# Sums over partitions as two rounded products instead of a whole one

## The chip, the cores and the metric

The kernel runs on the 8 cores of one Trainium2 chip; every core computes its own part of the output and nothing is exchanged between them. The metric is the device time of the slowest core in microseconds (us). Before the change it is 673.41 us, the median of 3 runs (672.42 to 673.72).

## The reference, cut to what matters

One layer of a transformer trunk over 2048 tokens of 1024 features: an RMSNorm, one input projection, two kinds of attention side by side (8 heads with forget gates, 8 heads with a latent of 128 for keys and values), an output projection, a squared-ReLU network, a last RMSNorm. What the change touches are the means of squares in the norms:

```python
def _rmsnorm(x, g):
    xf = x.astype(jnp.float32)
    y = xf * lax.rsqrt(jnp.mean(xf * xf, axis=-1, keepdims=True) + EPS)
    return (y * g.astype(jnp.float32)).astype(x.dtype)
```

It is used on the input x (over 1024 features), on the query latent (256) and on the key-value latent (128).

## The kernel before, in words

The kernel has four stages. Only the first, `project`, is changed. It computes, for all 2048 tokens, the keys, the latent, a rotary key with the gates ("misc") and the values of the first kind of attention, and for the core's own 256 tokens the queries. The tokens go in 9 blocks of 256: block 0 is the core's own tokens, blocks 1 to 8 are all tokens. Features lie on the partitions, in 8 chunks of 128, and tokens along the free axis, so a mean over features is a sum over partitions: a product with a 128x128 matrix of ones.

Each large product is made from two rounded parts (`fp32r`, high and low) of each operand as three rounded products (`product`, L241). ScalarE rounds a block of x to its high part (`high`, L386) and squares it (L390), VectorE subtracts to get the low part (`low`, L516), and GpSimd adds the squares over the eight chunks (`add_squares`, L345): three adds of 128x512 into `lanes`, and a last one of 128x256 into `total`. The sums over partitions (`over_partitions`, L761) take whole float32 operands: `sums(n)` takes total of block n, `latent_sums(n)` takes the squares of block n's latent (`lat_sq`, made by ScalarE in `latent_square`, L423).

The order of the work is written out by hand on each engine, and semaphores tie the engines together; every engine runs its instructions in that order. On TensorE block n is: lm_part (the latent and misc), sums(n), four key products in two halves, two value products, latent_sums(n). Exceptions: in block 2 sums(2), latent_sums(1) and the two sums of the query latent stand together between the halves of the keys; sums(8) stands between the values of block 7; latent_sums(8) stands between the halves of the keys of block 8.

VectorE in block n: the low parts of block n + 1 (L516), the norm of block n's tokens (`variance` L549, `inverse` L557 to L560, `by_token` L567), `read_latent(n)` (L581 to L589, with the latent's values that ScalarE squares), `rotary_key(n)` (eight instructions, L595 to L604), `read_keys(n)` (L613), the gates' running sums (L660 to L666), the norm of the latent (L549, L557 to L560, L643 to L646). Block 1 is different: read_latent(1), low parts of block 2, the keys, the queries (L636, L638), then rotary_key(1). In block 8 the gates' sums of block 7 stand ahead of read_latent(8), and rotary_key(8) is followed by one half of the keys and the latent's variance.

GpSimd: add_squares(n), then for n of at least 2 the low parts of the keys of block n - 1 (`low_keys`, L366). ScalarE: high and square of the next block, the first guesses of the inverse roots (L415, L417), latent_square(n), the gates (L455), the keys' high parts (L437), the values out of PSUM (L256).

Of the kernel before, what the change touches and what calls it, by code (L numbers as in the profile page):

```python
# [23 lines left out]
F32 = mybir.dt.float32  # L24
F32R = mybir.dt.float32r
BF16 = mybir.dt.bfloat16
ALU = mybir.AluOpType
ACT = mybir.ActivationFunctionType
# [3 lines left out]
P = 128  # L32
# [11 lines left out]
BT = 256  # L44
# [94 lines left out]
LAST = BLOCKS - 1  # L139


def project(nc, memory, signals, block, io, keep, feat, v_dram, aug, fixed):

    sb, sem = makers(nc, memory, signals, "p")
# [29 lines left out]
    lanes, total, var, dev = (sums_home[:, cols(i, 2), :] for i in range(4))  # L174
    rstd, rstd_t = sb("rstd", [P, 2, BT]), sb("rstd_t", [P, BLOCKS, 2])
    steps = sb("steps", [P, 4, BT])
    rough, kr_a, kr_b = (steps[:, i, :] for i in range(1, 4))
    lat_raw, lat_sq = sb("lat_raw", [P, 2, BT]), sb("lat_sq", [P, 2, BT])
    lat_n = sb("lat_n", [P, BT])

    ql_raw = keep["absorb_raw"][:, :, :].rearrange("p a b -> p (a b)").rearrange("p (i c) -> p i c", i=2)
# [7 lines left out]
    ones, junk = keep["ones"], raw_rest[:, 2 * W_HEADS + 4 * BT:2 * W_HEADS + 4 * BT + P]  # L189
# [4 lines left out]
    q_ps, lat_sum_ps, rope_ps = banks[5:8], banks[6], (banks[5], banks[7])  # L194
# [5 lines left out]
    x_high, x_ready, squared, summed = sem("x_high"), sem("x_ready"), sem("squared"), sem("summed")  # L200
    w_high, w_ready = sem("w_high"), sem("w_ready")
    plain_done, plain_high = sem("plain_done"), sem("plain_high")
    nq, ql_n = sums_home[:, 0:4, :], sb("ql_n", [P, 2, OWN])
    q_chunk_done, k_done, lm_done, v_done = sem("q_chunk_done"), sem("k_done"), sem("lm_done"), sem("v_done")
    sums_done, lat_sums_done, q_sums_done = sem("sums_done"), sem("lat_sums_done"), sem("q_sums_done")
    var_done, log_done, guess_done = sem("var_done"), sem("log_done"), sem("guess_done")
    rstd_t_done, lm_read, k_read, v_read, q_read = (sem("rstd_t_done"), sem("lm_read"), sem("k_read"),
# [2 lines left out]
    lat_in, lat_squared, q_lat_in, q_lat_squared = (sem("lat_in"), sem("lat_squared"), sem("q_lat_in"),  # L210
                                                   sem("q_lat_squared"))
# [130 lines left out]
    @block.gpsimd  # L342
    def _(pool):
        def add(out, a, b):
            return nc.gpsimd.tensor_tensor(out, a, b, ALU.add)  # L345

        def add_squares(n):

            first = QTR * n
            pool.wait_ge(squared, first + 2)  # L350
            if n > 0:
                pool.wait_ge(summed, first)
            add(lanes[:, :, :], square[:, 0], square[:, 1]).then_inc(summed, 1)
            for q in range(2, QTR):
                pool.wait_ge(squared, first + q + 1)
                pool.wait_ge(summed, first + q - 1)
                add(lanes[:, :, :], lanes[:, :, :], square[:, q % 2]).then_inc(summed, 1)
            pool.wait_ge(summed, first + QTR - 1)
            if n >= 2:

                pool.wait_ge(sums_done, n - 1)
            add(total[:, n % 2, :], lanes[:, 0, :], lanes[:, 1, :]).then_inc(summed, 1)

        def low_keys(n, b):
            pool.wait_ge(k_high, 2 * (n - 1) + b + 1)
            nc.gpsimd.tensor_tensor(k_stage[:, b, 1].bitcast(F32R), k_stage[:, b, 1], k_stage[:, b, 0],  # L366
                                    ALU.subtract).then_inc(k_low, 1)

        for n in range(BLOCKS):
            add_squares(n)  # L370
            if n >= 2:
                for b in range(2):
                    low_keys(n - 1, b)
        for b in range(2):
            low_keys(LAST, b)

    @block.scalar
    def _(act):
# [39 lines left out]

        def latent_square(n):
            act.wait_ge(lat_in, n)  # L420
            if n > 2:
                act.wait_ge(lat_sums_done, n - 2)
            nc.scalar.activation(lat_sq[:, n % 2, :], lat_raw[:, n % 2, :], ACT.Square).then_inc(lat_squared, 1)  # L423

        def read_values(n, t):
# [79 lines left out]
    @block.vector  # L505
    def _(dve):
        link = Chain(dve, dve_step)
        nc.vector.memset(ones[:, :], 1.0)
        nc.vector.memset(carry[:, :], 0.0)
        nc.vector.memset(wk_hi[:, :, W_KEYS:COL_MISC + MISC_LO].bitcast(F32), 0.0)  # L510
        nc.vector.memset(keep["krs"][3 * ROPE:P, :].bitcast(F32), 1.0).then_inc(consts_set, 1)
# [63 lines left out]
        def read_latent(n):  # L575

            r = rstd[:, n % 2, :]
            dve.wait_ge(lm_done, n)
            if n > 2:
                dve.wait_ge(lat_squared, n - 2)  # L580
            nc.vector.tensor_copy(low_misc[0:MISC, :], lm_ps[MISC_LO:MISC_LO + MISC, 1, :])  # L581
            nc.vector.tensor_tensor(lat_raw[:, n % 2, :], lm_ps[:, 0, :], r, ALU.mult).then_inc(lat_in, 1)
            dve.wait_ge(lat_in, n)
            if n > 2:
                dve.wait_ge(gate_log, n - 2)
            both = misc[0:MISC, n % 2, :]
            nc.vector.tensor_tensor(both, lm_ps[0:MISC, 1, :], low_misc[0:MISC, :], ALU.add).then_inc(lm_read, 1)
            dve.wait_ge(lm_read, n)
            nc.vector.tensor_tensor(both, both, r[0:MISC], ALU.mult).then_inc(gate_in, 1)  # L589
            dve.wait_ge(gate_in, n)  # L590

        def rotary_key(n):
            krs, tok = keep["krs"], cols(n - 1, BT)
            swapped = low_misc[2 * ROPE:3 * ROPE, :]
            link(nc.vector.stream_shuffle(swapped, misc[0:ROPE, n % 2, :], HALVES_SWAPPED))  # L595
            dve.wait_ge(trig_landed[n % 2], 32 * ((n + 1) // 2))
            nc.vector.tensor_tensor(kr_a[0:ROPE, :], misc[0:ROPE, n % 2, :], trig[0:ROPE, n % 2, :], ALU.mult)
            op = nc.vector.tensor_tensor(kr_b[0:ROPE, :], swapped, trig[2 * ROPE:3 * ROPE, n % 2, :], ALU.mult)
            op.then_inc(rotated, 1)
            dve.wait_ge(rotated, n)  # L600
            link(nc.vector.tensor_tensor(kr_a[0:ROPE, :], kr_a[0:ROPE, :], kr_b[0:ROPE, :], ALU.add))
            link(nc.vector.tensor_copy(krs[0:ROPE, tok], kr_a[0:ROPE, :]))
            nc.vector.tensor_copy(krs[2 * ROPE:3 * ROPE, tok], krs[0:ROPE, tok].bitcast(F32))
            link(nc.vector.tensor_tensor(krs[ROPE:2 * ROPE, tok], kr_a[0:ROPE, :], krs[0:ROPE, tok].bitcast(F32),  # L604
                                         ALU.subtract))

        def read_keys(n, b):
            dve.wait_ge(k_done, 2 * (n - 1) + b + 1)
            if n > 1:
                dve.wait_ge(k_stored[b], 32 * (n - 1))  # L610
            else:
                dve.wait_ge(w_ready, COUNT_X)
            nc.vector.tensor_tensor(k_stage[:, b, 1], k_ps[b][:, :, :], wide(rstd[:, n % 2, :], 2),  # L613
                                    ALU.mult).then_inc(k_read, 1)
# [75 lines left out]
            read_keys(1, b)  # L690
        read_queries()
        rotary_key(1)

        def norm_tokens(n):
            variance(("x", n))
# [8 lines left out]
        for n in range(2, LAST):  # L704
            for q in range(QTR):
                low(n + 1, q)
            norm_tokens(n)
            read_latent(n)
            rotary_key(n)
            for b in range(2):  # L710
                read_keys(n, b)
            if n == 2:
                variance(("lat", 1))
                variance(("q", 0))
                inverse(("lat", 1), lat_n[:, :])
                norm_latent(1)
                inverse(("q", 0), lat_n[:, :])
                norm_query()
            gate_sums(n - 1)
            if n + 1 == LAST:  # L720
                norm_tokens(LAST)
            variance(("lat", n))
            inverse(("lat", n), lat_n[:, :])
            norm_latent(n)
        gate_sums(LAST - 1)
        read_latent(LAST)
        rotary_key(LAST)
        read_keys(LAST, 0)
        variance(("lat", LAST))
        gate_sums(LAST)  # L730
# [8 lines left out]
    def _(pe):  # L739
# [19 lines left out]
        def over_partitions(out, parts):  # L759
            for i, part in enumerate(parts):  # L760
                op = nc.tensor.matmul(out, ones[:, :], part, start=i == 0, stop=i == len(parts) - 1)  # L761
            return op

        def sums(n):
            pe.wait_ge(summed, QTR * (n + 1))
            if n < 2:

                if n == 1:
                    pe.wait_ge(var_done, ORDER["x", 0] + 1)
                out = v_ps[1][:, n, :]  # L770
            else:

                if n == 2:
                    pe.wait_ge(q_read, 4)
                else:
                    pe.wait_ge(var_done, ORDER["x", n - 1] + 1)
                out = sum_ps[:, 0, :]
            over_partitions(out, [total[:, n % 2, :]]).then_inc(sums_done, 1)

        def latent_sums(n):  # L780
            pe.wait_ge(lat_squared, n)

            if n > 1:
                pe.wait_ge(var_done, ORDER["lat" if n > 2 else "q", n - 1 if n > 2 else 0] + 1)
            over_partitions(lat_sum_ps[:, 0, :], [lat_sq[:, n % 2, :]]).then_inc(lat_sums_done, 1)

        pe.wait_ge(consts_set, 1)

# [1473 lines left out]
```

## Time and profile before

| | |
|---|---|
| median of 3 runs | 673.41 us |
| profiled execution | 673.71 us |
| span of its slowest core (core 6) | 671.9 us |
| spans of the eight cores | 667.6 to 671.9 us |
| PE busy | 646.3 us (96%) |
| VectorE (DVE) busy | 481.9 us (72%) |
| ScalarE (ACT) busy | 318.7 us (47%) |
| GpSimd (POOL) busy | 101.7 us (15%) |

The profile is of one execution, on the slowest core if nothing else is said; times in it count from the first instruction of that core. PE is TensorE's products; they are pipelined, and their recorded lengths overlap, so the distance between two starts, or the length of their piece in the chain, tells what one costs, not its recorded length. The chain of waits goes back from the last instruction to what released it, step by step. A line number is a line of the kernel.

### The profile page before, as it was taken

To read this page: it belongs to the slowest core of one execution; us is meant where nothing else is said; L and a number is where in the kernel's file an instruction comes from. 1 tells how busy PE (TensorE), PEld (TensorE's weight loads), DVE (VectorE), ACT (ScalarE), POOL (GpSimd) and SP (SyncE) were. 2 spreads that over 40 slices of the span, in tenths; PEclk is the share of its full clock that TensorE was granted. 3 is DMA by queue.
4 is the path that set the end of the run, shared out by engine and by line. 5 is a ranking of instruction groups with operands and counts; after the bars stand their busy time and mean duration, and the time that the engine had idled before them with its cause. 6 is when DMAs were issued, how large, how long until landed. Compare 5 with 4: busy or idle time off the path is not lost.

```text
span 671.9 us, 10570 instructions; the slowest of 8 cores (667.6 to 671.9 us)
## 1 busy us (share of the span) xinstructions
PE 646.3 (96%) x4022; PEld 563.1 (84%) x4022; DVE 481.9 (72%) x885; ACT 318.7 (47%) x519; POOL 101.7 (15%) x75
## 2 busy tenths in 40 slices
PE   4899999999999999999999999999999999999995
PEld 4788988989899898788888867678799999999994
DVE  5589988868686796788888687678666555555554
ACT  5555455455443563554434334324464444444443
POOL 2144313513333105710000011000000000000000
PEclk9999999999999999999999999999899999999998
DMA  7784522522423319654562132105466565556631
GB/s 197 200 232 130 162 84 80 161 84 80 112 95 103 111 22 218 146 111 100 122 137 55 36 122 77 50 1 150 144 184 217 186 188 188 187 188 189 188 95 62
DMA packets 71219, 87.22 MB, mean 130 GB/s; under 512 B 37368, under 2 KB 55736, under 8 KB 70520
## 3 DMA queue, kind: packets, MB, share of 16 engines
q1 hardware_dynamic: 70881, 86.03, 45.1%
q8 instruction: 32, 0.52, 0.3%
q10 hardware_dynamic: 288, 0.52, 0.2%
q14 instruction: 18, 0.15, 0.1%
HBM read 72.77 MB, written 13.80 MB: 129 GB/s over the span
## 4 chain that ended last, share of the span: by engine, by line
PE 88%; DVE 6%; DMA 4%; ACT 1%; issue 1%; SPq 0%; DVEq 0%; ACTq 0%
PE psum L2016 30%; PE psum L241 29%; PE psum L1663 5%; PE psum L1677 5%; PE psum L1388 4%; DMA p_raw_rest<-w_kv 2%; PE psum L1317 2%; PE psum L1361 2%; PE psum L1363 2%; PE psum L1318 2%; DMA p_raw_rest<-w_q 2%; PE psum L1309 1%; PE psum L761 1%; DVE f_part_max L1238 1%; PE psum L751 1%; PE psum L749 1%
## 5 line engine op out<-in xcount | busy, mean ns | idle before, releaser
L241 PE MATMUL psum<-k_work_hi,p_wk_hi 128*128 128x256 f32 x320 | 93.0, 291 | 4.0 <-DVE p_wk_lo L531 4.0
L241 PE MATMUL psum<-k_work_lo,p_wk_hi 128*128 128x256 f32 x320 | 90.4, 282 | 0.0
L241 PE MATMUL psum<-k_work_hi,p_wk_lo 128*128 128x256 f32 x320 | 90.2, 282 | 0.0
L1892 DVE TENSOR_TENSOR c_w_lo<-k_w_raw,c_w_hi 128x1024 fp32r<-128x1024 f32 x48 | 58.5, 1222 | 31.8 <-ACT c_w_hi L1802 31.8
L241 PEld LDWEIGHTS psum<-k_work_hi,p_wk_hi 128*128 128x128 f32 x320 | 61.0, 191 | 5.6 <-DVE p_wk_lo L531 5.0
L241 PEld LDWEIGHTS psum<-k_work_lo,p_wk_hi 128*128 128x128 f32 x320 | 60.8, 190 | 0.6
L241 PEld LDWEIGHTS psum<-k_work_hi,p_wk_lo 128*128 128x128 f32 x320 | 60.7, 190 | 0.0
L241 PE MATMUL psum<-k_value_hi,k_work_lo 128*128 128x512 f32 x128 | 50.9, 398 | 0.0
L241 PE MATMUL psum<-k_value_hi,k_work_hi 128*128 128x512 f32 x128 | 50.9, 398 | 0.0
L2016 PE MATMUL psum<-k_work_hi,c_w_hi 128*128 128x256 f32 x176 | 50.1, 284 | 0.5 <-DVE k_work_lo L1897 0.5
L1802 ACT ACTIVATE c_w_hi<-k_w_raw 128x1024 fp32r<-128x1024 f32 x48 | 49.0, 1046 | 2.5 <-DMA k_w_raw<-w_ff 1.3
L2016 PE MATMUL psum<-k_work_lo,c_w_hi 128*128 128x256 f32 x176 | 49.9, 284 | 0.0
L2016 PE MATMUL psum<-k_work_hi,c_w_lo 128*128 128x256 f32 x176 | 49.9, 284 | 0.0
L516 DVE TENSOR_TENSOR k_work_lo<-k_work_raw,k_work_hi 128x512 fp32r<-128x512 f32 x36 | 40.1, 1158 | 5.8 <-ACT k_work_hi L386 5.5
L1814 ACT ACTIVATE c_relu<-psum 128x256 f32<-128x256 f32 x32 | 12.2, 382 | 67.1 <-PE psum L2016 67.1
L1548 ACT ACTIVATE m_e_full<-psum 128x512 f32<-128x512 f32 (+5 forms) x48 | 21.6, 484 | 39.6 <-PE psum L1663 24.7
L1596 DVE TENSOR_TENSOR k_work_raw<-k_work_raw,m_e_full 128x512 f32<-128x512 f32 (+5 forms) x48 | 27.7, 604 | 15.2 <-ACT m_e_full L1548 14.6
L1892 DVE TENSOR_TENSOR k_w_first_lo<-k_w_raw,k_w_first_hi 128x1024 fp32r<-128x1024 f32 x22 | 26.8, 1221 | 14.9 <-ACT k_w_first_hi L1802 14.9
L1677 PE MATMUL psum<-m_e_full,k_latt 128*128 128x512 f32 (+5 forms) x96 | 36.7, 494 | 0.1
L1663 PE MATMUL psum<-k_value_hi,k_lat_hi 128*128 128x512 f32 (+5 forms) x96 | 36.1, 457 | 0.0
L366 POOL TENSOR_TENSOR k_latt<-k_latt 128x512 fp32r<-128x512 f32 x16 | 22.6, 1428 | 86.9 <-ACT k_latt L437 86.9
L1165 ACT ACTIVATE k_work_raw<-psum 128x1024 f32<-128x1024 f32 (+1 forms) x16 | 14.7, 917 | 43.7 <-DVE psum L1277 43.7
(273 smaller groups left out, 1864.1 us busy)
## 6 DMA issues: line engine op xcount, KB each, us to landing
k_w_raw<-w_ff SPq DMA_DIRECT2D x64, 512.0 KB, 4.5
k_work_raw<-x_t SPq DMA_DIRECT2D x32, 256.0 KB, 3.2
feat<-k_latt SPq DMA_DIRECT2D x32, 256.0 KB, 2.6
v_dram<-p_raw_rest SPq DMA_DIRECT2D x16, 256.0 KB, 3.0
k_w_raw<-w_o SPq DMA_DIRECT2D x8, 512.0 KB, 5.6
p_raw_rest<-w_kv SPq DMA_DIRECT2D x5, 596.0 KB, 6.6
p_wk_hi<-feat SPq DMA_DIRECT2D x4, 512.0 KB
p_wk_lo<-feat SPq DMA_DIRECT2D x4, 512.0 KB, 6.5
```

The lines of the kernel that those rows point to most:

```text
L241: op = nc.tensor.matmul(out, w[i], a[j], start=start and k == 0, stop=stop and k == 2, skip_group_check=shared)
L366: nc.gpsimd.tensor_tensor(k_stage[:, b, 1].bitcast(F32R), k_stage[:, b, 1], k_stage[:, b, 0], ALU.subtract).then_inc(k_low, 1)
L516: nc.vector.tensor_tensor(act_lo[:, n % 2, cols(q, XC), :], x_sb[:, q, :, :], hi, ALU.subtract).then_inc(x_ready, 1)
L1165: nc.scalar.activation(e_full[i % E_SLOTS][:, :, seen], src, ACT.Exp).then_inc(exped, 1)
L1388: last = nc.tensor.matmul(o_ps[0:HD + ONES, s, lo:OWN], value_tile(s, j), e_full[i % E_SLOTS][:, b, lo:], start=j == 0, stop=j == KT - 1)
L1548: last = nc.scalar.activation(e_full[:, i % SLOTS, bank, used], s_ps[:, (i + 1) % 2, bank, used], ACT.Exp)
L1596: last = nc.vector.tensor_tensor(total, total, part, ALU.add)
L1663: last = nc.tensor.matmul(out, w, a, start=k == 0, stop=k == 3 and not masked)
L1677: last = nc.tensor.matmul(out, turned[:, j, :], heads(e_full[:, i % SLOTS, bank, 0:GROUP * (P - lo)]), start=j == 0, stop=j == (t + 1) * P ...
L1802: nc.scalar.activation(w_hi[i % RING], raw[:, i % RAW, :], ACT.Copy).then_inc(w_high, 1)
L1892: nc.vector.tensor_tensor(w_lo[i % RING], raw[:, i % RAW, :], w_hi[i % RING].bitcast(F32), ALU.subtract).then_inc(w_ready, 1)
L2016: op = nc.tensor.matmul(out, w[i], a[j], start=start and k == 0, stop=stop and k == 2)
```

## The change

The sums n = 2 to 8 of x and all sums of the key-value latent become two rounded products that accumulate, of a rounded part and of what the rounding left. GpSimd makes both parts of total with two more instructions, and the parts have one buffer, so total(n) now waits for sums(n - 1) and not for sums(n - 2). ScalarE squares the latent a second time into the rounded part, and latent_square(n) waits for latent_sums(n - 1). VectorE subtracts (`low_square`), behind rotary_key(n), and latent_sums(n) waits for that. The ones are rounded once at the start. The sums of blocks 0 and 1 and of the query latent stay whole.

```diff
@@ add_squares, GpSimd
-            if n >= 2:
-
-                pool.wait_ge(sums_done, n - 1)
-            add(total[:, n % 2, :], lanes[:, 0, :], lanes[:, 1, :]).then_inc(summed, 1)
+            if n < 2:
+                add(total[:, n % 2, :], lanes[:, 0, :], lanes[:, 1, :]).then_inc(summed, 1)
+                return
+            pool.wait_ge(sums_done, n)
+            add(total[:, n % 2, :], lanes[:, 0, :], lanes[:, 1, :])
+            add(total_halves[:, 0, :], lanes[:, 0, :], lanes[:, 1, :]).then_inc(total_step, 1)
+            pool.wait_ge(total_step, n - 1)
+            nc.gpsimd.tensor_tensor(total_halves[:, 1, :], total[:, n % 2, :], total_halves[:, 0, :].bitcast(F32),
+                                    ALU.subtract).then_inc(summed, 1)
@@ latent_square, ScalarE
-            if n > 2:
-                act.wait_ge(lat_sums_done, n - 2)
+            if n > 1:
+                act.wait_ge(lat_sums_done, n - 1)
+            nc.scalar.activation(lat_sq_halves[:, 0, :], lat_raw[:, n % 2, :], ACT.Square)
             nc.scalar.activation(lat_sq[:, n % 2, :], lat_raw[:, n % 2, :], ACT.Square).then_inc(lat_squared, 1)
@@ VectorE
-        nc.vector.memset(ones[:, :], 1.0)
+        link(nc.vector.memset(ones[:, :], 1.0))
+        link(nc.vector.tensor_copy(ones[:, :].bitcast(F32R), ones[:, :]))
...
+        def low_square(n):
+            dve.wait_ge(lat_squared, n)
+            nc.vector.tensor_tensor(lat_sq_halves[:, 1, :], lat_sq[:, n % 2, :], lat_sq_halves[:, 0, :].bitcast(F32),
+                                    ALU.subtract).then_inc(lat_sq_split, 1)
...
         rotary_key(1)
+        low_square(1)
...
             rotary_key(n)
+            low_square(n)
             for b in range(2):
                 read_keys(n, b)
...
         rotary_key(LAST)
+        low_square(LAST)
         read_keys(LAST, 0)
@@ TensorE
+        def rounded_over_partitions(out, halves):
+            nc.tensor.matmul(out, ones[:, :].bitcast(F32R), halves[:, 0, :], start=True, stop=False)
+            return nc.tensor.matmul(out, ones[:, :].bitcast(F32R), halves[:, 1, :], start=False, stop=True)
...
-            over_partitions(out, [total[:, n % 2, :]]).then_inc(sums_done, 1)
+            if n < 2:
+                over_partitions(out, [total[:, n % 2, :]]).then_inc(sums_done, 1)
+            else:
+                rounded_over_partitions(out, total_halves).then_inc(sums_done, 1)
...
         def latent_sums(n):
-            pe.wait_ge(lat_squared, n)
+            pe.wait_ge(lat_sq_split, n)
...
-            over_partitions(lat_sum_ps[:, 0, :], [lat_sq[:, n % 2, :]]).then_inc(lat_sums_done, 1)
+            rounded_over_partitions(lat_sum_ps[:, 0, :], lat_sq_halves).then_inc(lat_sums_done, 1)
```

## Rows read from the trace of the kernel before

**Rows 1.** The page: the chain of waits, shares of the span by engine

```profile
PE 88%; DVE 6%; DMA 4%; ACT 1%; issue 1%; SPq 0%; DVEq 0%; ACTq 0%
```

**Rows 2.** PE's waits, 0 to 270 us: for what, us in total, times, longest

```profile
PE psum L241 <- DVE k_lat_lo L531: 9.4, 1, 9.4
PE psum L241 <- DVE p_wk_lo L531: 4.0, 2, 3.1
```

**Rows 3.** The chain in order of time: start, us on the chain, what

```profile
92.14 0.43 PE psum L761 x2
92.57 2.82 PE psum L241 x24
```

**Rows 4.** PE in order of time: start, recorded length, operation, operands (two answers)

```profile
73.40 0.59 PE L761 MATMUL psum<-p_sums_home,k_ones 128*128 128x256 f32 x2
73.83 0.59 PE L761 MATMUL psum<-p_lat_sq,k_ones 128*128 128x256 f32 x2
...
226.58 0.59 PE L761 MATMUL psum<-p_sums_home,k_ones 128*128 128x256 f32 x2
...
232.62 0.59 PE L761 MATMUL psum<-p_lat_sq,k_ones 128*128 128x256 f32 x2
...
243.40 0.59 PE L761 MATMUL psum<-p_lat_sq,k_ones 128*128 128x256 f32 x2
```

**Rows 5.** VectorE in order of time, 61 to 78 us; in brackets its idle time

```profile
61.42 2.32 DVE L516 TENSOR_TENSOR k_work_lo<-k_work_raw,k_work_hi 128x512 fp32r<-128x512 f32 x3
...
70.48 0.41 DVE L598 TENSOR_TENSOR p_steps<-p_low_misc,p_trig 32x256 f32<-32x256 f32 x1
...
71.38 1.27 DVE L602 CAST k_krs<-p_steps 32x256 fp32r<-32x256 f32 x1
...
74.09 0.92 DVE L604 TENSOR_TENSOR k_krs<-p_steps,k_krs 32x256 fp32r<-32x256 f32 x1
75.04 2.50 DVE L516 TENSOR_TENSOR k_work_lo<-k_work_raw,k_work_hi 128x512 fp32r<-128x512 f32 x4
```

**Rows 6.** GpSimd in order of time: total(2), adds of block 3, total(3), total(8)

```profile
61.18 0.80 POOL L345 TENSOR_TENSOR p_sums_home<-p_sums_home 128x256 f32<-128x256 f32 x1
...
70.94 2.99 POOL L345 TENSOR_TENSOR p_sums_home<-p_sums_home,p_square 128x512 f32<-128x512 f32 x2 [0.74 <-ACT p_square L390]
74.00 0.72 POOL L345 TENSOR_TENSOR p_sums_home<-p_sums_home 128x256 f32<-128x256 f32 x1
...
214.41 1.07 POOL L345 TENSOR_TENSOR p_sums_home<-p_sums_home 128x256 f32<-128x256 f32 x1
```

**Rows 7.** VectorE in order of time, blocks 7 and 8

```profile
204.84 0.43 DVE L549 TENSOR_SCALAR p_sums_home<-psum 128x256 f32<-128x256 f32 x1 [4.25 <-PE psum L761]
...
222.85 0.41 DVE L604 TENSOR_TENSOR k_krs<-p_steps,k_krs 32x256 fp32r<-32x256 f32 x1
...
233.32 0.43 DVE L549 TENSOR_SCALAR p_sums_home<-psum 128x256 f32<-128x256 f32 x1 [0.89 <-PE psum L761]
...
244.19 0.42 DVE L604 TENSOR_TENSOR k_krs<-p_steps,k_krs 32x256 fp32r<-32x256 f32 x1
```

**Rows 8.** PE after idle time, cores 6, 1, 5; stretches of cores 6, 1, 5

```profile
32.76 0.58 PE L241 MATMUL psum<-k_work_hi,p_wk_hi 128*128 128x256 f32 x1 [3.06 <-DVE p_wk_lo L531]
...
30.73 0.49 PE L241 MATMUL psum<-k_work_hi,p_wk_hi 128*128 128x256 f32 x1 [2.11 <-DVE p_wk_lo L531]
...
32.31 0.39 PE L241 MATMUL psum<-k_work_hi,p_wk_hi 128*128 128x256 f32 x1 [3.19 <-DVE p_wk_lo L531]
...
32.00:34.00 2.00, 1.24 (x6) 1.24 (x7) 2.00 (x4) 2.00 (x5) 0.45 (x1) 0.56 0.27 37
34.00:36.00 2.00, 2.00 (x12) 2.00 (x12) 2.00 (x4) 1.56 (x4) 1.48 (x1) 0.59 0.84 241
...
32.00:34.00 2.00, 2.00 (x11) 2.00 (x10) 2.00 (x3) 1.92 (x4) 1.68 (x1) 0.50 0.82 236
...
32.00:34.00 2.00, 1.69 (x14) 1.69 (x15) 2.00 (x5) 2.00 (x5) 0.85 (x1) 1.00 0.21 17
```

The stretches' columns: length, busy time and instructions of PE, PE's weight loads, VectorE, ScalarE and GpSimd, PE's granted clock as a share of 2.4 GHz, the busy share of the DMA engines, GB/s.

More of the change, by code:

```diff
@@ L178, in project @@
     lat_raw, lat_sq = sb("lat_raw", [P, 2, BT]), sb("lat_sq", [P, 2, BT])
+    total_halves, lat_sq_halves = sb("total_halves", [P, 2, BT], F32R), sb("lat_sq_halves", [P, 2, BT], F32R)
     lat_n = sb("lat_n", [P, BT])
@@ L204, in project @@
     q_chunk_done, k_done, lm_done, v_done = sem("q_chunk_done"), sem("k_done"), sem("lm_done"), sem("v_done")
+    total_step, lat_sq_split = sem("total_step"), sem("lat_sq_split")
     sums_done, lat_sums_done, q_sums_done = sem("sums_done"), sem("lat_sums_done"), sem("q_sums_done")
```

## The prediction

> **What bounds the kernel now.** I read the chain of waits first: TensorE (PE) holds 88% of it [rows 1]. Then PE's waits up to 270 us, the stretch that holds everything the change touches: two groups, together 13.4 us, all before 46 us and all for weights [rows 2]. From 46 to about 269 us PE never waits, so what is taken from PE there comes off the end one for one, and a wait put there comes onto it one for one. The reader is to see in [rows 3] what a sum costs and in [rows 4] when PE issues the sums that matter; [rows 5 to 7] show when the two other engines would have their operands ready; [rows 8] show what an idle PE has cost besides.
>
> **What is removed: PE time.** A whole product of 128x256 with ones is recorded as two instructions and holds the chain for 0.43 us; 24 rounded products of the same shape hold it for 2.82 us, 0.1175 us each [rows 3]. Two rounded products instead of a whole one: 0.43 - 0.235 = 0.195 us less. sums(n) for n = 2 to 8 is 7 of them, latent_sums(n) for n = 1 to 8 is 8: 15 x 0.195 = 2.9 us. PE's order is unchanged, and the chip runs rounded and whole products one behind the other now without a gap [rows 4], so I add nothing for the change of kind. Bounds: 0 (two rounded ones as dear as a whole one) to 2.9 us.
>
> **What is added beside PE.** ScalarE: 8 more squares of 256 columns. They start when the latent's values are there, and low_square comes some ten VectorE instructions later; PE waits for ScalarE nowhere in this stretch [rows 2]. VectorE: one cast of the ones at the start, under 0.5 us, hidden because PE waits 9.4 us for its first weights [rows 2]; and 8 low_square, of the form and size of L604, 0.41 us free [rows 7]. GpSimd: in 7 blocks two more adds of 128x256, of 0.72 to 1.07 us as now [rows 6]. The new wait before total(n), for sums(n - 1), binds nothing: total(3) starts at 74.00 us and sums(2) is issued at 73.40 and shortened; behind it stand the low keys, which come later anyhow. The sums themselves have room: total(8) now ends at 215.48 [rows 6], two adds make it about 217.6, and sums(8) is issued after 226 us.
>
> **What is added on PE: two waits.** latent_sums(n) no longer waits for ScalarE's square but for low_square(n), which VectorE does behind the whole of rotary_key(n). In blocks 2 to 7 there is room: rotary_key(7) ends at 223.26 us and latent_sums(7) is issued at 232.62 [rows 4, 7], and VectorE idles 4.25 us for PE in each block. In two places there isn't.
>
> First, latent_sums(1). PE issues it at 73.83 us, directly behind sums(2) [rows 4], and behind it queue the sums of the query latent, half of block 2's keys and all that follows. rotary_key(1) ends at 75.01 [rows 5]. With sums(2) shorter PE arrives at 73.63. If low_square(1) ran at once, 75.04 + 0.42 = 75.46: a wait of 1.8 us, the lower end. But VectorE is held up by GpSimd here: L602, a cast, lies in one of GpSimd's adds and takes 1.27 us, and L604 takes 0.92 us beside total(3) against 0.41 us in block 7 [rows 5 to 7]. The new adds of total(2) begin at 61.98, when VectorE has three L516 to do; each of them costs it 0.6 to 0.7 us, a little under the 0.72 of such an add, 1.3 us in all (0.65 if only one gets between). The last L516 then ends at 65.0 instead of 63.74; lm_part(2), which needs it, runs from about 63 to 66 us, and I count no wait there. All from there to L604 hangs on that: the keys are read later, ScalarE and through it GpSimd come later, and the pattern shifts as a whole. At its end total(3) brings two adds more, and low_square(1) waits for at least one: 0.6, if L604 waits also 1.2. So it ends between 76.7 and 77.95, and PE waits 3.1 to 4.3 us. I take 3.7; the wait without any hold-up, 1.8, stays in the range.
>
> What the rows show, that a VectorE operation with two operands from SBUF starts only when a GpSimd operation is through, the Trainium skill states as a rule (SBUF — State Buffer, section "SBUF: two separate sides"): the ports that the two share are an exclusive lock, and whoever comes second "fully blocks". The trace agrees where L604 loses 0.5 us. By that rule the first wait is 3.7 us, without it 1.8, and the sum 1.9 us apart.
>
> Second, latent_sums(8), which PE issues at 243.40, in the middle of its block and not at the end. VectorE's work since latent_sums(7) is one piece: L549 at 233.32 to the end of rotary_key(8) at 244.61 [rows 7]. With low_square(8) behind it, 245.05; GpSimd is idle. PE and the start of this piece both come 0.2 us earlier, as latent_sums(7) is shorter, so the wait is 245.05 - 243.40 = 1.7 us. Two GpSimd adds behind total(8) and low_square(7) make VectorE about 1.1 us later before it; that eats its 0.9 us of idle time ahead of L549 [rows 7] and leaves 0.1 to 0.2: 1.8 us. The upper end, with both adds in full (1.3 us) and the blocks' 0.45, is 2.4. Behind it the time isn't made up: PE's next 25 us follow without a wait [rows 2].
>
> **An idle PE's clock.** After the idle time near 30 us the granted clock fell to 1.2 GHz on core 6 (idle 3.06 us) and on core 1 (2.11 us), not on core 5 (3.19 us) [rows 8]. On core 6 it lost 1.24 x 0.44 + 2.00 x 0.41 = 1.4 us. The first wait is that long. I count two thirds, 0.9 us; bounds 0 and 1.4. The second wait is shorter than any of these, and I count nothing.
>
> **The sum.** -2.9 + 3.7 + 1.8 + 0.9 = +3.5 us. The profiled execution took 673.71 us (span 671.9 and 1.8 around it), 0.3 above the median of 673.41; +3.5 on the median is 676.9 us.
>
> **The rivals.**
> One, the waits are short: GpSimd's adds fall into gaps of VectorE, low_square(1) runs at once, the clock holds: -2.9 + 1.8 + 1.7 = +0.6, 674.0 us. For it: L598 in the same stretch takes 0.41 us between held ones [rows 5]. Against: total(2)'s adds begin exactly when three L516 stand there.
> Two, faster: low_square hides in all 8 blocks, because the profile's starts of PE run ahead of its real arrival by over 3 us or because rotary_key(1) and (8) come earlier. Then -2.9: 670.5 us. For it: PE is the bound, VectorE idles in every block. Against: at 73.83 and 243.40 VectorE is seen to be 1.2 us short of even starting. It decides the other way from the point where both waits together are under 2.9 us.
> Three, the change doesn't do what it says: two rounded products take 0.43 us like the whole one. Then 3.7 + 1.8 + 0.9 = +6.4: 679.8 us. Against: 24 rounded ones in 2.82 us.
> Four, both waits at their upper ends and the clock down behind both: -2.9 + 4.3 + 2.4 + 2.8 = +6.6: 680.0 us.
>
> **Chances.** Forecast 0.70 (675.3 to 678.4), rival one 0.14, two 0.08, three 0.03, four 0.05. Within 0.2% (1.35 us, about what this measurement can tell from no change) lies nearly all of rival one: 0.15; slower by more 0.77; faster by more 0.08. The range, 674.0 to 678.6, holds the forecast and rival one at its middle.
>
> **What the changed profile would show.** In the list of PE's waits a new one for low_square, twice, of about 3.7 and 1.8 us, at 73 to 77 and near 245 us, and none at blocks 2 to 7. L516 before the first would take 1.3 us longer for its three. The pairs of rounded products hold the chain 0.235 us. The granted clock behind the first wait says whether the 0.9 us are there. The prediction is wrong if PE's waits between 46 and 269 us sum to less than 2.9 us, or if other instructions of PE begin to wait, for GpSimd's sums above all.

## The result, and the profile after

The changed kernel takes 680.44 us against 673.72 us of the kernel before in the same comparison (medians of five runs each). The ratio is 1.0093, 95% interval 1.0071 to 1.0115, which is 6.3 us slower. In a second comparison, which stood beside its parts, the ratio is 1.0081 (1.0059 to 1.0102), 5.5 us. Forecast were +3.5 us and a range of 674.0 to 678.6 us: the sign holds, the size doesn't, and the time lies outside the range.

The ratios, here and below, and the median times of the table are of runs in which the chip held down no core's clock for long, as it does at times with any kernel, and the means over cores leave out the cores that it held down (mean clock under 0.98).

PE's waits of the changed kernel up to 290 us, on core 0 (columns as in [rows 2], the three longest):

```profile
PE psum L243 <- DVE k_lat_lo L540: 9.6, 1, 9.6
PE psum L782 <- DVE p_lat_sq_halves L603: 4.9, 2, 2.9
PE psum L243 <- DVE p_wk_lo L540: 3.5, 1, 3.5
```

The first and the last are those of [rows 2]. The middle one is new, and it is the two waits that were forecast: PE waits for low_square (L603) at two sums. No third one is there, on any core. The chain of waits shows what a rounded sum holds; L782 and L783 are its two products:

```profile
99.01 0.12 PE psum L782
99.13 0.12 PE psum L783
```

0.12 us each against the 0.43 us of a whole one [rows 3]. PE at the two waits, in order of time:

```profile
78.04 0.58 PE L782 MATMUL psum<-p_lat_sq_halves,k_ones 128*128 128x256 f32 x1 [2.94 <-DVE p_lat_sq_halves L603]
...
250.15 0.39 PE L782 MATMUL psum<-p_lat_sq_halves,k_ones 128*128 128x256 f32 x1 [2.01 <-DVE p_lat_sq_halves L603]
```

VectorE ahead of the first wait; L525, L612, L616 and L618 are the L516, L598, L602 and L604 of [rows 5]:

```profile
62.44 3.41 DVE L525 TENSOR_TENSOR k_work_lo<-k_work_raw,k_work_hi 128x512 fp32r<-128x512 f32 x3
...
72.61 0.41 DVE L612 TENSOR_TENSOR p_steps<-p_low_misc,p_trig 32x256 f32<-32x256 f32 x1
...
73.50 1.28 DVE L616 CAST k_krs<-p_steps 32x256 fp32r<-32x256 f32 x1
...
76.20 0.92 DVE L618 TENSOR_TENSOR k_krs<-p_steps,k_krs 32x256 fp32r<-32x256 f32 x1
77.16 0.83 DVE L603 TENSOR_TENSOR p_lat_sq_halves<-p_lat_sq,p_lat_sq_halves 128x256 fp32r<-128x256 f32 x1
77.91 3.01 DVE L525 TENSOR_TENSOR k_work_lo<-k_work_raw,k_work_hi 128x512 fp32r<-128x512 f32 x4
```

and GpSimd beside it (total(2) and total(3) with the two instructions added to each, compare [rows 6]):

```profile
62.21 0.80 POOL L347 TENSOR_TENSOR p_sums_home<-p_sums_home 128x256 f32<-128x256 f32 x1
62.97 1.18 POOL L347 TENSOR_TENSOR p_total_halves<-p_sums_home 128x256 fp32r<-128x256 f32 x1
64.24 1.06 POOL L368 TENSOR_TENSOR p_total_halves<-p_sums_home,p_total_halves 128x256 fp32r<-128x256 f32 x1
...
76.12 0.72 POOL L347 TENSOR_TENSOR p_sums_home<-p_sums_home 128x256 f32<-128x256 f32 x1
76.80 0.90 POOL L347 TENSOR_TENSOR p_total_halves<-p_sums_home 128x256 fp32r<-128x256 f32 x1
77.78 0.79 POOL L368 TENSOR_TENSOR p_total_halves<-p_sums_home,p_total_halves 128x256 fp32r<-128x256 f32 x1
```

The three L525 take 3.41 us instead of 2.32, as GpSimd's two new instructions lie between them; the pattern behind shifts as a whole, with the same held instructions (L616, L618); and low_square is held by one add: 0.83 us, the longest of the eight low_square of this core, whose shortest and median are half of that (lengths in ns, shortest, median, longest):

```profile
L603 DVE TENSOR_TENSOR p_lat_sq_halves<-p_lat_sq,p_lat_sq_halves x8: 425/426/833, 77.2 to 249.7; 128x256 fp32r<-128x256 f32 x8
```

Then the granted clock. Span and clock of two cores of the same execution:

```profile
core 0: 679.6 us, clock 0.981
core 1: 671.5 us, clock 0.995
```

Stretches of core 0 behind its two waits (columns as in [rows 8]):

```profile
76.00:80.00 4.00, 1.96 (x7) 1.69 (x7) 3.95 (x6) 0.00 (x0) 2.42 (x4) 0.65 0.37 75
80.00:84.00 4.00, 4.00 (x20) 3.91 (x19) 2.86 (x8) 0.83 (x2) 0.00 (x0) 0.50 0.81 255
...
252.00:256.00 4.00, 4.00 (x25) 4.00 (x25) 3.52 (x8) 0.58 (x2) 1.42 (x1) 0.66 0.12 36
```

Behind both waits PE of core 0 runs at 1.2 GHz for some microseconds, behind the first one through the whole of 80 to 84 us (clock 0.50). Core 1 has the same two waits (2.92 and 2.01 us) and keeps its clock behind both. The two cores are 8.1 us apart, while the kernel before had its eight cores within 4.3 us. The waits are common to all cores, the clock is not, and the metric takes the slowest.

The two waits are not all of these 8.1 us. Core 0 was also at the lower clock behind a wait for weights at the start and at the beginning of the next stage, places where no changed sum stands:

```profile
32.00:36.00 4.00, 2.04 (x9) 2.05 (x10) 3.82 (x8) 3.95 (x8) 1.21 (x1) 0.61 0.48 136
36.00:40.00 4.00, 4.00 (x19) 3.68 (x18) 3.03 (x5) 2.28 (x5) 0.67 (x1) 0.54 0.91 261
...
284.00:288.00 4.00, 3.73 (x12) 2.37 (x11) 3.02 (x7) 3.94 (x4) 3.91 (x4) 0.68 0.48 105
```

Length times missing clock, summed over all stretches there, gives 5.1 us behind the two waits of core 0 and as much again in these other places; core 1 lost 1.7 us in all before its last 10 us. So the slowest core is one on which several falls came together.

### The profile page after: what moved, and what is told of

Read it like the earlier page. It is cut to its first block, busy times and chain, and to the rows that moved or that the text cites. A ratio compares the mean times of both kernels' runs of the same rounds, so it can differ in the third digit from the quotient of the medians.

```text
span 679.6 us, 10609 instructions; the slowest of 8 cores (671.5 to 679.6 us)
## 1 busy us (share of the span) xinstructions
PE 649.5 (96%) x4022; PEld 566.6 (83%) x4022; DVE 488.8 (72%) x894; ACT 321.0 (47%) x527; POOL 114.1 (17%) x89
## 4 chain that ended last, share of the span: by engine, by line
PE 80%; DVE 12%; DMA 3%; issue 2%; ACT 2%; SPq 0%; DVEq 0%; ACTq 0%
PE psum L2040 30%; PE psum L243 23%; PE psum L1687 5%; PE psum L1701 5%; PE psum L1412 4%; PE psum L1341 2%; DMA p_raw_rest<-w_q 2%; PE psum L1385 2%; PE psum L1387 2%; PE psum L1333 2%; PE psum L1342 2%; DMA p_raw_rest<-w_kv 1%; DVE k_work_lo L525 1%; PE psum L773 1%; DVE f_part_max L1262 1%
## 5 line engine op out<-in xcount | busy, mean ns | idle before, releaser
L243 PE MATMUL psum<-k_work_lo,p_wk_hi 128*128 128x256 f32 x320 | 92.3, 288 | 0.0
L243 PE MATMUL psum<-k_work_hi,p_wk_lo 128*128 128x256 f32 x320 | 92.0, 287 | 0.0
L243 PEld LDWEIGHTS psum<-k_work_hi,p_wk_hi 128*128 128x128 f32 x320 | 62.9, 197 | 4.4 <-DVE p_wk_lo L540 3.9
L243 PEld LDWEIGHTS psum<-k_work_lo,p_wk_hi 128*128 128x128 f32 x320 | 62.6, 196 | 0.5
L243 PEld LDWEIGHTS psum<-k_work_hi,p_wk_lo 128*128 128x128 f32 x320 | 62.7, 196 | 0.0
L525 DVE TENSOR_TENSOR k_work_lo<-k_work_raw,k_work_hi 128x512 fp32r<-128x512 f32 x36 | 41.2, 1187 | 4.8 <-ACT k_work_hi L393 4.5
```

Of the source, the lines that this page charges most:

```text
L243: op = nc.tensor.matmul(out, w[i], a[j], start=start and k == 0, stop=stop and k == 2, skip_group_check=shared)
L525: nc.vector.tensor_tensor(act_lo[:, n % 2, cols(q, XC), :], x_sb[:, q, :, :], hi, ALU.subtract).then_inc(x_ready, 1)
```

## The experiments

Theory A: the loss is the two waits, 4.9 us on PE's side, and the lower clock that follows them on some cores. Rival B: what the waits don't explain comes from elsewhere, from GpSimd's added instructions or the start. Rival C: a wait costs its length and the clock nothing. The table puts the means over cores in one place. "At full clock" is the mean span times the mean granted clock; "lost" is the rest, (1 - clock) x span, from falls anywhere in the kernel. All kernels of a group stood beside runs of the kernel before, whose mean core was 669.2, 669.0 and 669.0 us in the three groups.

| kernel | mean core, us | at full clock | lost to the clock | median time, us | ratio to before |
|---|---|---|---|---|---|
| before (three groups) | 669.0 to 669.2 | 665.7 to 665.8 | 3.2 to 3.5 | 673.1 to 673.3 | |
| early, early_again | 666.2, 666.3 | 662.9, 663.0 | 3.3, 3.3 | 670.0, 669.7 | 0.9975, 0.9953 |
| x_only | 667.5 | 664.2 | 3.3 | 671.7 | 0.9981 |
| lat_only, lat_only_again | 671.2, 671.2 | 667.9, 667.7 | 3.3, 3.6 | 674.9, 675.1 | 1.0031 (again) |
| last_late | 669.6 | 665.0 | 4.6 | 673.4 | 1.0010 |
| first_late | 670.0 | 665.5 | 4.5 | 675.0 | 1.0024 |
| fill | 671.7 | 668.3 | 3.3 | 675.5 | 1.0030 |
| change_again | 673.5 | 667.4 | 6.1 | 678.6 | 1.0081 |

The means have a standard error of 0.1 to 0.3 us, the changed kernel's 0.3 to 0.4.

**The waits taken away (early).** low_square is issued before rotary_key, in block 1 behind the low parts of block 2; all else is the change.

```diff
             low(2, q)
+        low_square(1)
         for b in range(2):
             read_keys(1, b)
         read_queries()
         rotary_key(1)
-        low_square(1)
...
+            low_square(n)
             rotary_key(n)
-            low_square(n)
...
+        low_square(LAST)
         rotary_key(LAST)
-        low_square(LAST)
```

> All of the change stays, but low_square stands ahead of rotary_key in blocks 2 to 8 and, in block 1, behind the low parts of block 2. Theory A (the change's loss is the two waits of PE for low_square, 4.9 us, and the lower clock that follows them on some cores): no wait for low_square is left, only the shorter products remain, 15 x 0.17 us: 2.6 us less than the kernel before, about 671 us. Rival B (the loss beyond the waits comes from what else was added: GpSimd's adds that hold VectorE, the start with its cast): the part of 4 us that the waits don't explain stays, and the time is 674 to 676 us.

PE's waits up to 290 us on its slowest core, the two longest:

```profile
PE psum L243 <- DVE k_lat_lo L540: 9.4, 1, 9.4
PE psum L243 <- DVE p_wk_lo L540: 3.5, 4, 2.0
```

and sums(2) with latent_sums(1), issued one behind the other:

```profile
73.24 0.28 PE L782 MATMUL psum<-p_total_halves,k_ones 128*128 128x256 f32 x1
73.36 0.28 PE L783 MATMUL psum<-p_total_halves,k_ones 128*128 128x256 f32 x1
73.48 0.28 PE L782 MATMUL psum<-p_lat_sq_halves,k_ones 128*128 128x256 f32 x1
73.60 0.28 PE L783 MATMUL psum<-p_lat_sq_halves,k_ones 128*128 128x256 f32 x1
```

The wait for low_square is gone, and the mean core is 3.0 us under the kernel before: 15 x 0.2 us, the whole saving and nothing against it. All of GpSimd's and ScalarE's added instructions and the start's cast are in this kernel, so they cost nothing that can be seen: B falls. The ratio of the first runs, 0.9975, has an interval of 0.9933 to 1.0017, too wide to decide; early_again has more runs of the same kernel.

> The kernel of early once more, for an interval: its first runs put the mean of the undisturbed cores 3.0 us under the kernel before, but only three of them were undisturbed on all cores. Theory A: no wait for low_square on any core, 15 x 0.2 us saved, slowest core 2.5 to 3.5 us under the kernel before, 0.4 to 0.5%. Rival B (the first runs were a chance of the clock): within 1 us of before.

0.9953, interval 0.9934 to 0.9973, about 3.2 us faster than the kernel before. This version beats both kernels.

**One part alone (x_only, lat_only).** x_only splits the sums of x alone, lat_only the latents' alone; the other stays as before. Both are cut here to TensorE's side, against the changed kernel.

```diff
# x_only
-            pe.wait_ge(lat_sq_split, n)
+            pe.wait_ge(lat_squared, n)
...
-            rounded_over_partitions(lat_sum_ps[:, 0, :], lat_sq_halves)
+            over_partitions(lat_sum_ps[:, 0, :], [lat_sq[:, n % 2, :]])
# lat_only
-                rounded_over_partitions(out, total_halves).then_inc(sums_done, 1)
+                over_partitions(out, [total[:, n % 2, :]]).then_inc(sums_done, 1)
```

> Only the sums of x are split (GpSimd's two added instructions in 7 blocks, the cast at the start); the latents' sums are as before. Theory A: nothing waits, 7 x 0.17 = 1.2 us less than before, about 672.5 us. Rival B (GpSimd's holds or the start cost): 1 to 3 us slower than before.

1.7 us less on the mean core (7 x 0.2 is 1.4), and 0.9981 (0.9965 to 0.9997). PE waits for no operand of a sum, on any core. A holds.

> Only the latents' sums are split (ScalarE's second square, low_square behind rotary_key, the cast at the start); GpSimd and the sums of x are as before. Theory A: 8 x 0.17 = 1.4 us saved; two waits of 1.7 us each, the first one shorter than in the changed kernel because GpSimd adds nothing to VectorE's lateness; +2 us and 1 to 3 us of clock: 675.5 to 678.5 us. Rival B: about +2 us, 675.5 us, as the clock costs nothing.

> The kernel of lat_only once more, to see its two shorter waits (1.6 and 1.5 us in the first run) on eight undisturbed cores. Theory A, with the clock hanging on how long PE idles: it falls behind them on fewer cores than behind the 2.0 and 2.9 us of the change, so mean core +1.5 to +2.0 us, slowest core +1.5 to +2.5 us. Rival (any wait of this kind brings the clock down): mean core +3 to +4 us.

Mean core +2.0 and +2.2 us, ratio 1.0031 (1.0017 to 1.0045). For lat_only theory A had expected 1 to 3 us of clock, and that missed: the loss to the clock is 3.3 us, no more than before, and the time, 674.9 us, is nearest to B's. In the second runs the mean core lies a little above A's +1.5 to +2.0 and well below the rival's +3 to +4. The two waits are shorter than the changed kernel's; PE's waits between 46 and 262 us on core 0 of the second execution:

```profile
PE psum L777 <- DVE p_lat_sq_halves L598: 3.0, 2, 1.6
```

and the stretches of that core in which they lie or which follow them, with the granted clock at 1.00:

```profile
72.00:76.00 4.00, 3.46 (x26) 3.36 (x27) 3.20 (x7) 0.70 (x2) 0.00 (x0) 1.00 0.42 133
...
244.00:248.00 4.00, 4.00 (x36) 4.00 (x35) 3.76 (x9) 1.09 (x3) 1.48 (x1) 1.00 0.04 8
```

Its first waits are 0.8 to 1.4 us on the eight cores, its second 1.6 us, and behind none of the 16 did the clock fall. It pays for its waits and not for a clock, so a kernel with waits is seen without the second term. One thing stays open: its recorded waits, 2.6 us on the mean core, less 8 x 0.2 us saved would be +1.1 us, and no run shows where the other 0.9 to 1.1 us go.

**One wait alone (first_late, last_late).** early, with low_square put back behind rotary_key in block 1 or in block 8.

```diff
# first_late, against early
             low(2, q)
-        low_square(1)
...
         rotary_key(1)
+        low_square(1)
# last_late, against early
-        low_square(LAST)
         rotary_key(LAST)
+        low_square(LAST)
```

> low_square behind rotary_key in block 1 only, as in the change; early in blocks 2 to 8. So the first wait alone. Against early, which measured 3.0 us under the kernel before on the mean of undisturbed cores: theory A (wait and clock): +2.9 us of wait on every core and the lower clock on about half of the cores, 1.4 to 3.4 us each, 1.2 on the mean: mean core +1.1 us, slowest core +2 to +4 us over the kernel before. Rival C (the wait costs its length only): mean core 0, slowest core 0 against before.

> low_square behind rotary_key in block 8 only; early elsewhere. So the second wait alone, 2.0 us. Theory A: -3.0 + 2.0 and the clock on about half the cores, 1.4 us each: mean core -0.2 us, slowest core 0 to +1 us against before. Rival C: -1.0 on both.

Against early the first wait costs the mean core 2.6 us at full clock and 1.2 us of clock, the second 2.1 and 1.3. first_late's mean core is 1.0 us over before (A: 1.1; C: 0), last_late's 0.6 over (A: -0.2; C: -1.0). The slowest core's median is 1.9 us over before in first_late, just under A's 2 to 4, and 0.3 us over in last_late, within A's 0 to 1. So C falls in both, and A was too low for the mean core of the second, as its clock fell more often than I thought. The wait in last_late, on core 2 and on core 0:

```profile
240.13 0.45 PE L782 MATMUL psum<-p_lat_sq_halves,k_ones 128*128 128x256 f32 x1 [2.03 <-DVE p_lat_sq_halves L603]
...
240.72 0.39 PE L782 MATMUL psum<-p_lat_sq_halves,k_ones 128*128 128x256 f32 x1 [2.00 <-DVE p_lat_sq_halves L603]
```

and the stretch behind it, again core 2 and core 0:

```profile
240.00:244.00 4.00, 3.87 (x19) 3.87 (x20) 3.71 (x8) 2.56 (x4) 1.63 (x1) 0.57 0.00 0
...
240.00:244.00 4.00, 3.28 (x27) 3.28 (x28) 3.87 (x8) 3.12 (x6) 1.48 (x1) 1.00 0.00 0
```

The same wait, 2.0 us; on core 2 the clock falls to half behind it, on core 0 it doesn't. It fell on six of the eight cores of this execution. In first_late it fell on four of eight.

**The same waits, filled (fill).** The changed kernel, with dummy products on PE while it would idle: 24 rounded ones ahead of the first sum, 16 ahead of the second, into the bank that the sum then overwrites. They are work that the reference doesn't ask for.

```diff
                     sums(2)
+                    fill(1, 24)
                     latent_sums(1)
...
                 if n == LAST and b == 0:
+                    fill(n, 16)
                     latent_sums(n)
```

> The changed kernel with dummy products on PE ahead of the two sums that wait: 24 rounded ones (2.8 us) ahead of latent_sums(1), 16 (1.9 us) ahead of latent_sums(8), into the bank that the sum then overwrites. PE reaches each sum as late as its operand is ready, so the sums come no earlier and no later. Theory A (the clock behind the waits is the larger part of the loss): the clock holds there, and the time is 2.3 us over the kernel before, 675.5 to 677 us, some 4 us under the changed kernel. Rival B: no change against the changed kernel, about 680 us.

PE of core 4 in order of time, at the first filled wait:

```profile
69.62 3.01 PE L808 MATMUL psum<-k_work_hi,p_wk_hi 128*128 128x256 f32 x24
72.47 0.28 PE L782 MATMUL psum<-p_lat_sq_halves,k_ones 128*128 128x256 f32 x1
```

and the stretch behind it:

```profile
72.00:76.00 4.00, 4.00 (x33) 3.90 (x32) 3.00 (x6) 0.83 (x2) 0.69 (x1) 1.00 0.51 151
```

The clock is 1.00 behind both places on cores 0, 1 and 5 too. The sum is issued 2.85 us behind the first dummy, about as late as behind the wait. The median is 675.5 us, 1.0030 (1.0015 to 1.0045): 2.3 us over before where the change itself is 5.5 to 6.3 over. The loss to the clock is that of the kernel before, 3.3 us. So some 3 to 4 us of the slowest core's loss are the clock's alone: PE does as little useful work in these stretches as in the changed kernel, but it isn't idle. On the mean core the gain is 1.8 us, because fill is 0.9 us dearer at full clock than the changed kernel; what makes up those 0.9 us is open.

**Whether the parts add up (change_again).**

> The changed kernel itself, on the chip and in the call of its parts. If both waits and their clocks add up: first_late's and last_late's differences from early add to this one's (about +4.0 and +2.8: 6.8 over early, +3.8 over before on the mean core), and slowest core about +6 us. If they don't add, a third term is left.

Over early the mean core is 7.3 us slower. first_late and last_late are 3.8 and 3.4 over early, 7.2 together, and 6.8 were expected: no third term beyond the standard errors is left. Of the 7.3 us 4.5 are there at full clock (the waits) and 2.8 are the clock's. The slowest core is 5.5 us over before where the mean core is 4.5: it lay 3.2 us over the mean of its eight, in the kernel before 2.1.

## Why the prediction was wrong, point by point

**What is removed** held: 0.195 us a sum and 2.9 us were forecast, early shows 3.0 [rows 3].

**Nothing else waits** held: PE of the changed kernel waits for low_square at two sums only, and the sums behind GpSimd's longer chain, ScalarE's second square and the cast at the start cost PE nothing (early). The room was read too widely, though: VectorE idles for PE ahead of the norm in blocks 5 to 7 (3.49, 4.25 and 4.25 us), not "in each block".

**The first wait** was taken at 3.7 us and is recorded as 2.9 on most cores. Its parts: the hold-up behind total(2) was forecast at 1.3 us and is 1.1; at the end I let low_square wait 0.6 us or, with L604, 1.2, and it waited 0.4. VectorE's L604 got its turn between total(3) and the first new add, as before [rows 5, 6]. PE came later as well: it issued sums(2) 12.26 us behind the start of the three L525, where it was 11.98 before [rows 4, 5]. On six of the 24 cores that have this wait it was 1.2 to 2.6 us, and on the mean core it cost 2.6. The rule of the Trainium skill on the two engines' shared ports (SBUF — State Buffer, "SBUF: two separate sides") is borne out: low_square takes 0.83 us beside GpSimd's add, against its median of 0.43. It was held by one add only, and the wait came out under the 3.1 to 4.3 us that the forecast drew from the hold-ups. The row that was given for rival one shows nothing of them: L598 ran while GpSimd was idle, in the 0.74 us ahead of its adds [rows 5, 6].

**The second wait** was taken at 1.8 us and is 2.0 [rows 4, 7].

Both waits together are 4.9 us as recorded (5.5 forecast). Had the rest been right, the time would have been lower than forecast, not higher.

**The step that failed is the clock's.** It was forecast as two thirds of 1.4 us behind the first wait, and "the second wait is shorter than any of these, and I count nothing". Three things were wrong in it.

First, the second wait does bring the clock down: on 14 of 24 cores in the three executions that have it (5, 3 and 6 of eight), not on none; that alone is 1.3 us on the mean core (last_late), and it is the larger part of what was missed there; the first wait's clock costs 1.2 (first_late) where 0.9 was counted. Three rows after idle times of 2.1 us and more [rows 8] show what follows those, and say nothing of a shorter one; a term with no row below was bounded at zero.

Second, a fall can last twice as long as the one in [rows 8]: of the 27 falls behind the two waits 24 cost 1.4 to 1.7 us and three, all behind the first wait, some 3 us. The one on core 0 of the profile after is of these: the clock was still at half through 80 to 84 us.

Third, I added a mean price to one core. Each core draws its own fall behind each wait, and the time is that of the slowest of eight: with two more draws on top of those elsewhere in the kernel it lies 3.2 to 3.9 us over the mean of its eight instead of 2.1.

These are +2.8 us on the mean core and 1.1 to 1.8 from the spread, against 0.9 counted.

Rival four, both waits at their upper ends and the clock down behind both, gave 680.0 us and was held at 0.05. Its time was met by luck, for half its reason: on the slowest core of the profile the clock did fall behind both, but the waits were not at their upper ends (4.3 and 2.4 us), and falls elsewhere made up for it. What rival two described, low_square hidden in all blocks and 2.9 us saved, is what early brings about.

## What to carry to other kernels

A wait of TensorE, where it bounds the kernel, is priced with its length and with what happens to the clock behind it, on every core anew. Here the slowest core paid for the unluckiest draw, so a row of one core wasn't the price. When a product's operand is split for a faster product, the split is put where its inputs are ready, not where the code that made them ends: here that place is all the difference between 6 us lost and 3 us won. Before a sum stands in the middle of a block, look at how far the engine that feeds it is from being done.

## What the runs showed that I had not expected

PE's clock fell behind idle times of 2.0 us about as often (14 of 24 cores) as behind those of 2.4 to 3.1 us (13 of 21), and behind none of 19 between 0.8 and 1.6 us. That is no limit, though. In other stretches it fell behind shorter idle times that lay close together: behind 0.70 and 0.27 us near 285 us on core 0 of the changed kernel, and behind 0.88, 0.21 and 0.51 us near 479 us on core 0 of the kernel before. What decides on which core it falls is open, as the same wait at the same place went both ways. Holding PE busy with dummy products at these two places paid: fill's median is about 3 us under that of change_again.
